# First weight tile requested ahead of the input rows; a quarter of the first products ahead of row 3's transposes

**Profile.** How to read it: one execution, slowest core, us unless ns; L and a number is a source line. 1 busy time by engine, 2 the same in 40 slices (tenths; PEclk the granted TensorE clock), 3 DMA queues, 4 the chain that set the end, 5 groups by cost and what they waited for, 6 DMA issues and landing times.

```text
span 796.4 us, 11156 instructions
## 1 busy us (share of the span) xinstructions
PE 785.1 (99%) x3803; PEld 664.1 (83%) x3803; DVE 585.6 (74%) x1006; ACT 392.5 (49%) x687; POOL 530.0 (67%) x324
## 2 busy tenths in 40 slices
PE   8999999999999999999999999999999999999996
PEld 7888888888888878888988888888888888878885
DVE  2699999999999879975633480158778988866217
ACT  5465564553634577421333443267676766564110
POOL 4689997996987763872564367157777766477430
PEclk9999999999999999999999999999999999999999
DMA  6333466565544325541334326236666674663412
GB/s 227 106 106 107 129 180 189 129 185 142 158 135 115 96 80 171 200 131 54 106 106 119 87 73 172 66 113 192 178 191 197 188 218 128 190 203 110 159 52 105
DMA packets 130030, 111.35 MB, mean 140 GB/s; under 512 B 16986, under 2 KB 109248, under 8 KB 129980
## 3 DMA queue, kind: packets, MB, share of 16 engines
q1 hardware_dynamic: 129980, 110.72, 47.3%
HBM read 88.85 MB, written 14.25 MB: 129 GB/s over the span
## 4 chain that ended last, share of the span: by engine, by line
PE 94%; DVE 2%; DMA 1%; issue 1%; POOL 1%; SPq 0%; ACT 0%; DVEq 0%; ACTq 0%
PE bank L1878 88%; PE bank L2190 1%; PE bank L2191 1%; DMA x_in<-in_x_dram 1%; DVE acc L1556 1%; PE bank L1968 1%; PE bank L1965 1%; PE bank L1966 1%; POOL pt_lo L975 1%; DVE bank L1563 0%; DMA prob_moved<-prob_kept 0%; PE bank L2063 0%; PE bank L2183 0%; POOL w_lo L823 0%; PE bank L2181 0%
## 5 line engine op out<-in xcount | busy, mean ns | idle before, releaser
L823 POOL TENSOR_TENSOR w_lo<-w_raw,w_hi 128x1024 fp32r<-128x1024 f32 x102 | 253.9, 2498 | 122.7 <-ACT w_hi L1016 115.1
L1473 DVE SCALAR_TENSOR_TENSOR bank<-u,conv_w,bank 128x512 f32<-128x512 f32 x291 | 193.6, 748 | 0.0
L1016 ACT ACTIVATE w_hi<-w_raw 128x1024 fp32r<-128x1024 f32 x102 | 107.4, 1057 | 107.1 <-DMA w_raw<-in_a_w_in_dram 42.4
L1878 PE MATMUL bank<-xt_hi,w_lo 128*128 128x512 f32 (+1 forms) x392 | 152.1, 388 | 0.0
L1878 PE MATMUL bank<-xt_hi,w_hi 128*128 128x512 f32 (+1 forms) x392 | 150.9, 385 | 0.0
L1878 PE MATMUL bank<-xt_lo,w_hi 128*128 128x512 f32 (+1 forms) x392 | 150.8, 385 | 0.0
L1878 PEld LDWEIGHTS bank<-xt_lo,w_hi 128*128 128x128 f32 x392 | 73.7, 188 | 15.1 <-issue 0.5
L1878 PEld LDWEIGHTS bank<-xt_hi,w_lo 128*128 128x128 f32 x392 | 73.7, 188 | 15.0 <-issue 0.5
L1878 PEld LDWEIGHTS bank<-xt_hi,w_hi 128*128 128x128 f32 x392 | 73.6, 188 | 14.8
L1878 PE MATMUL bank<-ht_hi,w_lo 128*128 128x512 f32 (+1 forms) x208 | 76.0, 365 | 0.0
L1878 PE MATMUL bank<-ht_lo,w_hi 128*128 128x512 f32 (+1 forms) x208 | 75.8, 365 | 0.0
(11 more groups left out here) (228 smaller groups left out, 1725.8 us busy)
## 6 DMA issues: line engine op xcount, KB each, us to landing
w_raw<-in_a_w_in_dram SPq DMA_DIRECT2D x48, 512.0 KB, 3.9
w_raw<-in_b_w_in_dram SPq DMA_DIRECT2D x20, 512.0 KB, 3.6
prob_kept<-prob SPq DMA_DIRECT2D x16, 640.0 KB, 3.5
prob_moved<-prob_kept SPq DMA_DIRECT2D x64, 160.0 KB, 3.2
w_raw<-in_a_w_out_dram SPq DMA_DIRECT2D x16, 512.0 KB, 4.1
w_raw<-in_b_w_out_dram SPq DMA_DIRECT2D x16, 512.0 KB, 3.6
stacked<-u_kept SPq DMA_DIRECT2D x48, 132.0 KB, 4.1
bundle_raw<-in_b_w_uq_dram SPq DMA_DIRECT2D x16, 256.0 KB, 4.3
```

The source lines that it names most:

```text
L823: nc.gpsimd.tensor_tensor(w_lo[slot][:], w_raw[raw][:], w_hi[slot][:].bitcast(F32), ALU.subtract).then_inc(w_lo_ready, 1)
L1016: nc.scalar.activation(w_hi[slot][:], w_raw[raw][:], ACT.Copy).then_inc(w_hi_ready, 1)
L1473: nc.vector.scalar_tensor_tensor(out=inner[:] if k < TAPS - 1 else acc[:, t, :], in0=u[:, t, k:k + SEQ], scalar=conv_w[:, column:column + ...
L1878: last = nc.tensor.matmul(out_ap, a, b, start=(start and n == 0 and m == 0), stop=(stop and n == len(parts) - 1 and m == 2))
```

**Starting point.**

- time, median of 3 runs: 799.83 us (798.99 to 800.45)
- the profiled execution, its own time: 798.19 us
- its span in the trace: 796.4 us
- TensorE matmul busy: 785.1 us, 99% of the span
- VectorE, ScalarE, GpSimd busy: 74%, 49%, 67%

**Computes.**

```python
def conformer_conv_branch(h, w_in, b_in, conv_w, conv_b, norm_g, norm_b, w_out, b_out):
    proj = h @ w_in + b_in                       # h is x: (1, 512, 1024), w_in: (1024, 3 * 2048)
    val, glu_gate, z = jnp.split(proj, 3, axis=-1)
    u = val * jax.nn.sigmoid(glu_gate)
    ...                                          # convolution, layer norm, silu, output projection
# then h = layer_norm(alpha * h + y), latent attention, and a second layer_norm
```

**Modification.** Weight chunk 0 is requested ahead of all four x blocks, and weight chunk 1 behind them. ScalarE splits chunk 0 before it touches the turned x. On TensorE, the transposes of row block 3 move behind the first 12 products of chunk 0; the 8 identity transposes stay ahead of row block 2.

```diff
+            load_columns(0, w_in_a, 0)
             for r in range(RT):
                 sp.dma_start(x_in[:, r, :], x_rows[:, r, :]).then_inc(x_landed[r], 16)
-                if r % 2 == 1:
-                    w = r // 2
-                    load_columns(w, w_in_a, w * CONV_WIDTH)
+            load_columns(1, w_in_a, CONV_WIDTH)
...
+            act.wait_ge(w_landed[0], 16)
+            nc.scalar.activation(w_hi[0][:, 0:CHUNK // 2], w_raw[0][:, 0:CHUNK // 2], ACT.Copy).then_inc(first_hi_ready, 1)
+            nc.scalar.activation(w_hi[0][:, CHUNK // 2:], w_raw[0][:, CHUNK // 2:], ACT.Copy).then_inc(w_hi_ready, 1)
             for q in range(2 * RT):
...
-                if q == 3:
-                    act.wait_ge(w_landed[0], 16)
-                    nc.scalar.activation(w_hi[0][:, 0:CHUNK // 2], w_raw[0][:, 0:CHUNK // 2], ACT.Copy
-                                         ).then_inc(first_hi_ready, 1)
-                    nc.scalar.activation(w_hi[0][:, CHUNK // 2:], w_raw[0][:, CHUNK // 2:], ACT.Copy
-                                         ).then_inc(w_hi_ready, 1)
...
-            for r in range(RT):
-                if r == RT // 2:
-                    keep_clock(8)
+            def turn_x(r):
                 pe.wait_ge(x_landed[r], 16)
...
+            turn_x(0)
+            turn_x(1)
+            keep_clock(8)
+            turn_x(2)
...
                 pe.wait_ge(first_hi_ready, 1)
                 pe.wait_ge(first_lo_ready, 1)
                 chunk_half(early, 0)
+                turn_x(3)
                 pe.wait_ge(w_hi_ready, 1)
```

**After the run.** The edit hardly moved the run time (+0.23%).

| | before | after |
|---|---|---|
| time, median of 13 runs each on the same chip | 798.99 us (797.54 to 800.78) | 800.79 us (800.12 to 801.80) |
| ratio, 95% interval | | 1.0023 (1.0015 to 1.0031) |
| span of the profiled execution | 796.4 us | 798.7 us |
| TensorE busy | 785.1 us | 786.2 us |
| first matmul of chunk 1 (first one with 512 columns) | 16.48 us | 18.62 us |

What follows compares the result with a forecast made beforehand. TensorE, 99% busy, was taken to bound the kernel, with slack only in its first 11 us. Products at 9.9 us plus 1.0 us for block 3's transposes, against 10.9, netted about zero: 799.9 us, range 798.7 to 801.2.

Steps and rivals of the forecast that it cites:

- likeliest case: Whole kernel: start gains and losses net about zero, 799.9 us; within 0.2% of before had chance 0.86.
- TensorE bounds the kernel and a loss in its first 11 us goes to the end undiminished: Whole kernel: TensorE 99% busy, slack only in the first 11 us; any idleness after 9.76 us is a loss.
- Each transfer that now lands ahead costs 1.3 to 1.4 us: Start, x landings: weights landing first delay blocks 0 and 1 by one transfer each, to 5.6 and 7.0 us.
- The term for block 1: Start, x landings: block 1 lands at 7.0 us, one transfer of 1.3 to 1.4 us later than before.
- Block 2 again at 8.5 us and block 3 at about 9.8 us: Start, x landings: block 3 remains the fifth large transfer, at about 9.8 us; block 2 lands at 8.5 us.
- Full speed comes later, near 7 to 8 us: TensorE's start: idle ahead of block 0 grows from 0.75 to about 2 us, delaying full speed from near 5.5 us.
- First products near 9.9 us instead of 10.9: TensorE, chunk 0: products start after block 2's transposes, near 9.9 instead of 10.9 us, with block 3's transposes still owed.
- 1.0 us still owed for block 3: TensorE, chunk 0: block 3's transposes, 0.9 to 1.1 us, still to be done after the first products start.
- the remainders are ready by then: Chunk 0: the remainders of blocks 0 and 1 are ready when first products start near 9.9 us, so no wait.
- The strongest way to the other side: TensorE's start: full speed only after 9 us, products 1 to 1.5 us later, about 801.2 us; slower chance 0.08.
- the forecast's line of 0.2%: Whole time: 1.6 us, dividing faster (chance 0.06), within (0.86) and slower (0.08).
- the half-speed case: TensorE's start: blocks 0, 1, identity transposes and block 2 take twice as long, products 1 to 1.5 us later, about 801.2 us.

**Why the prediction was right in its range and wrong in its likeliest case.**

**The main cause of the 1.8 us.** The input x comes in four row blocks, 0 to 3. Requesting the weights first made TensorE wait 2 us for block 0 and put the landing of block 1 on the chain of waits: it landed at 7.3 to 8.4 us in the six traces with this order, against about 5.5 us in the two with the old one. The long wait left the engine at half speed for block 1's transposes, which took 1.94 us where they take 1.09 us at full speed. With only that idle time filled with identity transposes, and everything else changed, the kernel took 799.50 us, 0.9995 (0.9985 to 1.0006) of before, where the change as it is took 1.0023 (1.0015 to 1.0031) and, measured again, 1.0020 (1.0010 to 1.0029). With the transfers and ScalarE's work put back, and TensorE's changed order alone left, it took 799.61 us, 0.9997 (0.9987 to 1.0008) of before. So either step takes the loss away clear of the noise. The opposite run is weaker: with only the transfers and ScalarE's work changed the kernel took 800.19 us, 1.0003 (0.9991 to 1.0015), which decides nothing, though chunk 1 began at 18.23 us in its trace.

**How the 2.14 us at the start of chunk 1 divide.** The marker is the first matmul of chunk 1, the second group of 128 weight columns, at 16.48 us before and 18.62 us after. Counted from the start of block 1's transposes to it (TensorE's old order turns block 3 ahead of all products):

| kernels with the changed transfers | block 1 starts | marker | from one to the other |
|---|---|---|---|
| the whole change | 8.07 us | 18.62 us | 10.55 us |
| the whole change, again | 7.84 us | 18.12 us | 10.28 us |
| the whole change, idle filled | 7.37 us | 17.17 us | 9.80 us |
| TensorE's old order | 8.41 us | 18.23 us | 9.82 us |
| TensorE's old order, idle filled | 7.97 us | 17.28 us | 9.31 us |

Half speed costs 10.55 - 9.80 = 0.75 us (10.28 - 9.80 = 0.48 us with the second trace, 9.82 - 9.31 = 0.51 us under the old order). Splitting chunk 0 around block 3 costs 9.80 - 9.31 = 0.49 us with the idle time filled, and 0.73 or 0.46 us without (10.55 or 10.28 less 9.82). With neither, a block 1 that starts at 8.07 us gives a marker at 8.07 + 9.31 = 17.38 us, 0.90 us after the 16.48 us of before: the late landing itself. For this one pair of traces, 0.90 + 0.75 + 0.49 = 2.14 us.

The first two shares are good to about 0.3 us. The 0.90 us is not firm, as it is taken against one trace of before, in which block 3, on which the old chain hangs, landed at 9.76 us. With the same requests and only TensorE's order changed, block 3 landed at about 10.65 us in another trace. The kernel before goes from block 3's first transpose to the marker in 16.48 - 9.80 = 6.68 us, so it would then have come there at about 17.4 us (an estimate), and the late landing would have cost nothing. The whole times do not show this share either: with the changed transfers, TensorE's old order and the idle time filled, the kernel took 799.72 us, 1.0004 (0.9992 to 1.0016) of before.

**Point by point.**

- *TensorE bounds the kernel and a loss in its first 11 us goes to the end undiminished.* Right to within 0.7 us: the span less the time of the first matmul of chunk 1 was 779.6 to 780.3 us in eight traces.
- *Each transfer that now lands ahead costs 1.3 to 1.4 us, so block 0 at 5.6 us and block 1 at 7.0 us.* Block 0 came at about 5.9 us, block 1 at 8.03 and 7.80 us. The term for block 1 was 0.8 to 1.0 us too small. The estimate had only the landings of blocks 0, 2 and 3 to go by and spread them evenly.
- *Block 2 again at 8.5 us and block 3 at about 9.8 us, as the same transfers stand ahead of them.* They landed at about 9.3 and 10.6 us in the trace of the changed kernel, 0.8 us later. It cost nothing, as TensorE took them up only at 10.6 and 13.0 us.
- *Full speed comes later, near 7 to 8 us, and block 0 is turned by 7.2, block 1 by 8.1 us.* The direction was right, the size not: full speed came at about 9.8 us, and near 9.1 and 9.5 us in the other two traces with the idle time left open, so block 1's transposes also ran at half speed. The traces have 0.22 us from one weight load to the next until 9.8 us after the long idle stretch, and 0.11 us from about 5.5 us after one of 0.75 us. The Trainium skill, page "TensorE: Matmul & The Clock Gate", Part 1, says of this clock that "the default state is throttled, and activity releases the throttle". The traces agree with that.
- *First products near 9.9 us instead of 10.9, block 3's transposes still owed, net zero.* This is the step that failed. By the same count of the chain, products began at 11.76 us, 1.86 us later than forecast: about 1.03 us of that is block 1's landing at 8.03 instead of 7.0 us, and 0.85 us its transposes at half speed. Instead of starting 1 us earlier than before they started 0.87 us later (11.52 against 10.65 us in the rows of single matmuls), and block 3's transposes were still to come.
- *1.0 us still owed for block 3.* From the first product to the marker it took 7.10 us against 5.83 us before, 1.27 us more. The transposes are 0.79 us of it (13.04 to 13.83 us), two more restarts of the products 0.17 us, which is the 1.0 us forecast, and 0.31 us is a wait that no term of the sum held: *the remainders are ready by then* was said of blocks 0 and 1, where it held by little (in the changed kernel they end at 11.4 us, products start at 11.5), and the forecast stopped there. The second 256 columns wait for block 3's remainders, which end 1.8 us after its late transposes (13.8 to 15.6 us), where the products between take only 1.5 us.
- *The strongest way to the other side: full speed only after 9 us, blocks 0, 1, the identity transposes and block 2 at half speed, products 1 to 1.5 us later.* The outcome was of this kind but not by this sum: full speed came after 9 us, yet only blocks 0 and 1 ran at half speed, the identity transposes and block 2 took 0.87 us each at full speed, and block 1's landing, which this case did not have, gave the other half of the delay. It deserved more than its chance of 0.08: the rows of before showed full speed only near 5.5 us with 0.75 us idle, and the forecast itself nearly tripled the idle time.

The likeliest case, 799.9 us, was 0.07 us above the 799.83 us then known of before; the measured difference is 1.8 us, 0.23% with an interval of 0.15 to 0.31%, so it cannot be told on which side of the forecast's line of 0.2% it lies. The measured 800.79 us lies inside the range, whose upper end, 801.2 us, had been set by the half-speed case. That it held is in part luck, as that end left out both the later landing of block 1 and the wait for block 3's remainders.

**What stays open.** Why the second x block lands about 1.3 us after the first in one order and 1.5 to 2.4 us after it in the other, and why it varies from run to run, was not tried, and so the share of the late landing in the loss stays open. The whole times alone do not rank the experiments other than the changed kernel.

**What to carry to other kernels.**

When the early transfers are asked for one after the other, as here, moving one to the front delays the first useful work of whoever waits for the others; work out the landing of each, and see which engine goes idle in between. On TensorE such idleness cost twice here, once as time and once as half speed in what followed it; dummy work up to the real landing took the second part away from block 1's transposes in all three traces that had it. When a step is moved behind others on one engine, add the latency of its consumers on the other engines and compare that with the work left to cover it.

**What the runs showed of the hardware that was not expected.**

- The printed granted clock did not show the slow start, in which equal instructions came at half the pace. In the changed kernel the stretch from 6 to 7 us has 5 matmuls and 1.00, the stretch from 10 to 11 us has 12 and 1.00. The columns are: the stretch, its length, busy time (and count) of TensorE, its weight loads, VectorE, ScalarE and GpSimd, then granted clock, share of the DMA engines and GB/s:

```profile
6.00:7.00 1.00, 1.00 (x5) 1.00 (x6) 0.00 (x0) 0.00 (x0) 1.00 (x2) 1.00 0.98 377
10.00:11.00 1.00, 1.00 (x12) 1.00 (x10) 0.87 (x2) 0.60 (x1) 0.00 (x0) 1.00 1.09 316
```

The spacing of equal instructions told the speed, the clock column did not.

- Equal work ahead does not fix when full speed comes. With 22 identity transposes from 1.54 us on, they took 4.22 and 4.28 us in two traces and 4.55 us in a third, where block 0's eight loads then still took 1.45 us instead of 0.86. With 10 identity transposes and 0.65 to 0.75 us idle, as before the change, full speed came at about 5.5 us in one trace and 6.5 us in another.
- Landings of 512 KB transfers in an unchanged order of requests move by about 1 us between executions: block 1 at 7.33, 7.8, 7.80, 7.93, 8.03 and 8.37 us in the six traces with the weights first, and block 2 at about 8.5 and 9.40 us in the two with the old order. A result that hangs on one of them needs several traces.
